# The sums over later keys as 0/1 products in the rounded format, joined over the heads, one unit later

## The chip, the cores and the metric

The kernel runs on one core of a Trainium2 chip. Times are device microseconds of one execution. Below, TensorE is PE in the profile's rows (its weight loads PEld), VectorE is DVE, ScalarE is ACT, GpSimd is POOL and SyncE, which issues most DMAs, is SP.

## The reference

A first block (three mixers, then a convolved feed-forward) is followed by a second block of two layers. Each of these layers has a feed-forward, three mixers with gates, and another feed-forward, on 256 tokens of width 1024. The change concerns one mixer, the stick-breaking attention of 4 heads of 64:

```python
def stick_breaking_attention(q, k, v):          # per block of 128 queries
    z = jnp.einsum('bhqd,bhkd->bhqk', qb, kf)
    mask = key_pos[None, :] < q_pos[:, None]
    log_beta = jax.nn.log_sigmoid(z)
    log_fail = jnp.where(mask, log_beta - z, 0.0)
    after = lax.cumsum(log_fail, axis=3, reverse=True) - log_fail
    w = jnp.where(mask, jnp.exp(log_beta + after), 0.0)
    return jnp.einsum('bhqk,bhkd->bhqd', w, vf)
```

`after` is, for a query and a key, the sum of `log_fail` over all later keys.

## The kernel before

All weights stream from memory in units of 128x2048 numbers, one after the other. SP loads a unit into a ring of three (`raw`). ScalarE makes a rounded copy `whi` of it (`split_act`, line 565) and VectorE the rest `wlo = raw - whi` (`split_dve`, line 579), for the unit three further on; each has four slots. TensorE multiplies in the rounded format (fp32r, `FR` in the code), with three products for one: high by high, high by low, low by high (`mm3`, lines 658 to 660). So a fp32 result comes out of products with two parts of each operand.

The mixers of a second-block layer are 30 units (`UNITS2`), and each engine has one program in which the units follow in order; the small work of the mixers is put between units by hand. An engine's program is strictly in order, and engines wait for one another by semaphores. `make_plan` lists every piece of TensorE's work in order; TensorE raises `pe_done` after each, and others wait by `job_done`. The results of unit after unit are dealt in turn to three PSUM banks, p0, p1 and p2; a fourth, p3, and the four banks of `big` take the small work. Before TensorE writes a bank, `place_free` waits until its last result has been read (`p2_read` and the like).

What stands around the change, in unit order:

- Units 2, 3: queries and keys. Unit 4: their products `z`, in `big`. Units 5 to 7: ScalarE and VectorE make from them `B_z` (log_beta) and `C_z` (log_fail), each 4 heads x 384 columns, with keys on partitions: 256 queries for the first 128 keys, then 128 queries for the last 128 keys. GpSimd masks `C_z` (line 640) and raises `lf_ready`.
- Units 8, 9 (`rg0`, `rg1`, one 512-column bank for each 128 tokens, `tm_half`): ScalarE takes them with a Silu (line 1844). After unit 8 `pool_means`, after unit 9 `pool_mix` (job pl2, line 1346) and `sb_after` (job sa, lines 1303 to 1312). In ScalarE's program for unit 9 stand first the two copies of pl2 (line 1840), then the two Silus.
- `sb_after` makes the sums over later keys with plain fp32 products: for each head a 0/1 triangle (`after`) by the first 256 columns, a tile of ones by the last 128, and the triangle by the last 128. TensorE runs each fp32 product as two passes.
- VectorE then adds the sums to `B_z` (line 2504); ScalarE takes the exponential (line 1848); GpSimd masks it (line 642) and raises `w_ready`; `sb_out` (after unit 12) multiplies by the values.
- Units 10 and 11 (`ga00`, `ga01`, `tm_half`): a gate, which ScalarE takes with a Tanh (line 1815). Unit 10 starts a result in two banks and waits for both at its top (lines 749 to 751); unit 11 ends it. After unit 11 `ret_scores` uses `big`. Units 12 and 13 are `ga10`, `ga11`.

The line that puts the work of unit 9 in TensorE's program:

```python
                    if u == 9:
                        pool_mix()
                        sb_after()
```

Of the kernel before, what the change touches and what calls it, by code (L numbers as in the profile page):

```python
# [30 lines left out]
P = 128  # L31
TOK = 256
# [50 lines left out]
C1 = {}  # L83
_at = 0
for _n, _w in (("ident", P), ("g_mem", KD), ("g_mix", KD), ("inv_freq", DROPE // 2), ("lam_re", ST), ("lam_im", ST),
               ("log_dt", ST), ("steps", P), ("ones", P), ("causal", 3 * P), ("g_qa", 3), ("g_kva", 2),
               ("g_xq", 1), ("g_xk", 1), ("b_glu", 4), ("ssm_d", 4), ("g_ffn", KD), ("b_gate", 3 * KD),
               ("gq_nope", 1), ("gk_nope", 1), ("gq_rope", DROPE), ("gk_rope", DROPE),
               ("conv_b", 2 * NF), ("conv_w", 6 * NF)):
    C1[_n] = (_at, _w)  # L90
    _at += _w
# [75 lines left out]
def make_plan():  # L167
    plan = Plan()
    turn = [0]

    def part(name, layer):
        plan.add(name, f"p{turn[0] % 3}", layer)
        turn[0] += 1

    def small(name, place, layer):
        plan.add(name, place, layer)

    def norm(tag, layer):
        for c in range(KD // 2):
            small(f"{tag}T{c}", None, layer)  # L180

    def early(after, cs):

        if after:
            for c in cs:
                small(f"{after[0]}U{c}", None, after[1])

    def ffn(tag, layer, u0, after):
        names = [("A0", "p0"), ("B0", "p1")]
        for i in range(1, NI):  # L190
            names += [(f"A{i}", "p0"), (f"B{i}", "p1")]
            if i < NI - 2:
                names.append((f"D{i - 1}", None))
        names += [(f"D{NI - 3}", None), (f"D{NI - 2}", None), (f"D{NI - 1}", "big")]
        for n, (name, place) in enumerate(names):
            if name == f"D{NI - 2}":
                small(f"{tag}D{NI - 1}t1a", None, layer)
                small(f"{tag}D{NI - 1}t1", None, layer)
            if place == "big":
                early(after, (0,))  # L200
                small(tag + name + "t0a", None, layer)
                early(after, (1,))
            small(tag + name, place, layer)
            plan.unit_end[(u0 + n, layer)] = tag + name

    def mix_job(j, layer, after):

        if j == "wou2":
            small("wot1a", None, layer)
            small("wot1", None, layer)  # L210
        if j == "wo":
            early(after, range(2))
            small(j, "big", layer)
            return True
        return False

    def layer(l):
        turn[0] = 0
        norm("f1", l)
        ffn("f1", l, 0, ("m", l))  # L220
        for c in (0, 1):
            small(f"mT{c}", None, l)
        part("rv1", l)
        for c in (2, 3):
            small(f"mT{c}", None, l)
        for u in range(U_MIX2):
            for j in UNITS2[u]:
                if mix_job(j, l, ("f2", l)):
                    pass
                elif j[-2:] in ("u0", "u1", "u2") or j[:2] == "mt":  # L230
                    small(j, None, l)
                else:
                    part(j, l)
                plan.unit_end[(U_FFN + u, l)] = j
            for j, place in {4: [("z", "big")], 5: [("pq", "p3")], 6: [("pk", "p3")], 8: [("pl1", "p3")],
                             9: [("pl2", "p3"), ("sa", "big")], 11: [("rs", "big")], 12: [("pv", "p3")],
                             13: [("ry", "big")], 19: [("rt", "big")]}.get(u, []):
                small(j, place, l)
        norm("f2", l)
        ffn("f2", l, U_FFN + U_MIX2, ("f1", l + 1) if l + 1 < LAYERS else None)  # L240

    norm("mem", None)
    turn[0] = 0
    for u in range(U_MIX1):
        if u == 11:
            small("cs", "big", None)
        for j in UNITS1[u]:
            if mix_job(j, None, ("f0", None)):
                pass
            elif j in ("kv", "qa"):  # L250
                small(j, "big", None)
            elif j[-2:] in ("u0", "u1", "u2"):
                small(j, None, None)
            elif j == "mv1":
                small(j, "p3", None)
            elif u < 7:
                part(j, None)
            else:

                small(j, f"p{turn[0] % 2}", None)  # L260
                turn[0] += 1
            plan.unit_end[(u, None)] = j
        for j, place in {2: [(f"xT{c}", None) for c in range(KD // 2)], 4: [("kT", "big")], 5: [("bT", "big")], 6: [("ssq", "p3"), ("xs", "big")], 9: [("xp", "big")],
                         10: [("xo", "big")], 24: [("tq0", "big")], 25: [("sc0", "big")],
                         26: [("tq1", "big")], 27: [("sc1", "big")], 28: [("pt0", "big")],
                         29: [("pv0", "p3"), ("pt1", "big")], 30: [("pv1", "p3")]}.get(u, []):
            small(j, place, None)
        if u == 6:
            turn[0] = 0
        for n, j in enumerate(S5_IN.get(u, [])):  # L270
            small(f"bu{j}", "p3" if n == 0 else "p2" if u < 10 else "b3", None)
        for j in S5_OUT.get(u, []):
            small(f"cy{j}", "p2" if j % 4 == 3 else None, None)
    norm("f0", None)
    ffn("f0", None, U_MIX1, ("f1", 0))

    for l in range(LAYERS):
        layer(l)
    return plan
# [29 lines left out]
def build_program(nc, ws, c1_d, c2_d, lc_d, bc_d, x_d, mem_d, pos_d, gfin_d, out_d):  # L309
    plan = make_plan()  # L310
    with ExitStack() as ctx:
# [17 lines left out]

        b_hi = sb("b_hi", [P, KD, TOK], FR)  # L330
        b_lo = sb("b_lo", [P, KD, TOK], FR)
        x = sb("x_rows", [P, T, D])
        c1 = sb("c1", [P, NC1])
        lc = sb("lc", [P, NLC])
# [60 lines left out]
        def small(n):  # L395
# [69 lines left out]
        strict4 = col2("strict").unsqueeze(1).to_broadcast([P, 4, 3 * P])  # L465
        A_z, C_z, B_z, D_z = (area(a, 1536).rearrange("p (h c) -> p h c", h=4)
                              for a in (GT, GT + 1536, W + 4608, MG))
        sbq, sbk, sbv = area(R, 512), area(R + 512, 512), area(R + 1024, 512)
        rq, rk, rt = area(R + 1536, 512), area(R + 2048, 512), area(R + 2560, 512)
        rv = area(R + 3072, 1024).rearrange("p (t n) -> p t n", t=T)  # L470
# [184 lines left out]
        def _(pe):  # L655
# [622 lines left out]
            for l in range(LAYERS):  # L1278
# [23 lines left out]

                def sb_after():

                    pe.wait_ge(S("lf_ready"), l + 1)
                    place_free(pe, "sa", l)
                    for h in range(SBH):
                        pe.matmul(big[:, h, 0:TOK], col2("after"), C_z[:, h, 0:TOK], start=True, stop=False)
                        pe.matmul(big[:, h, P:TOK], ones, C_z[:, h, TOK:3 * P], start=False, stop=True)
                        last = pe.matmul(big[:, h, TOK:3 * P], col2("after"), C_z[:, h, TOK:3 * P], start=True,  # L1310
                                         stop=True)
                    fin(last)

                def sb_out():
                    pe.wait_ge(S("w_ready"), l + 1)
# [54 lines left out]
                for u in range(U_MIX2):  # L1370
# [26 lines left out]
                        pool_means()  # L1397
                    if u == 9:
                        pool_mix()
                        sb_after()  # L1400
                    if u == 11:
                        ret_scores()
# [10 lines left out]
        def _(act):  # L1413
# [375 lines left out]
            layer_constants(0)  # L1789
            ffn(U_MIX1, None, "f0", conv=True)  # L1790

            for l in range(LAYERS):

                def layer_gain(name):
# [9 lines left out]
                for u in range(U_MIX2):  # L1804
# [28 lines left out]
                    if u == 8:  # L1833

                        act.wait_ge(S("rk_rot"), l + 1)
                        evac("pl1", rt, l, src=pb["p3"][:, :])
                    if u == 9:
                        job_done(act, "pl2", l)
                        for c in range(2):
                            ins = copy(b_hi[:, 2 + c, :], pb["p3"][:, c * TOK:(c + 1) * TOK], lcol("pool_scale", c))  # L1840
                        ins.then_inc(S("pl_hi"), 1)
                        for t in range(T):
                            job_done(act, f"rg{t}", l)
                            act.activation(rg[:, t * 512:(t + 1) * 512], bank(f"rg{t}", l)[:, :], ACT.Silu)\
                               .then_inc(read_sem(f"rg{t}", l), 1)
# [30 lines left out]
        def _(dve):  # L1876
# [580 lines left out]
            for l in range(LAYERS):  # L2457
# [23 lines left out]
                for u in range(U_MIX2):  # L2481
# [9 lines left out]
                    if u == 7:  # L2491
# [3 lines left out]
                        step(stt(B_z, z, 0.0, A_z, ALU.min, ALU.subtract))  # L2495
                        tt(C_z, B_z, z, ALU.subtract).then_inc(read_sem("z", l), 1)
                    if u == 9:
                        dve.wait_ge(S("pl_hi"), l + 1)
                        for c in range(2):
                            ins = stt(b_lo[:, 2 + c, :], pb["p3"][:, c * TOK:(c + 1) * TOK], lcol("pool_scale", c),  # L2500
                                      b_hi[:, 2 + c, :].bitcast(F32), ALU.mult, ALU.subtract)
                        ins.then_inc(read_sem("pl2", l), 1)
                        job_done(dve, "sa", l)
                        tt(B_z, B_z, big[:, :, 0:3 * P], ALU.add).then_inc(read_sem("sa", l), 1)
                    if u == 11:
                        job_done(dve, "rs", l)
                        tt(D_z, big[:, :, 0:3 * P], decay, ALU.mult).then_inc(read_sem("rs", l), 1)
# [288 lines left out]
```

## Time and profile before

| | |
|---|---|
| time, median of 3 runs | 1581.9 us (1581.02 to 1582.23) |
| span of the profiled execution | 1579.9 us |
| median less that span (the page lists no own time of the execution beside its span) | 2.0 us |
| TensorE busy | 1563.3 us (99%) |
| VectorE busy | 1098.9 us (70%) |
| ScalarE busy | 862.8 us (55%) |
| GpSimd busy | 97.5 us (6%) |
| granted TensorE clock, mean | 1.000 |
| moved by DMA | 305.36 MB, 193 GB/s |

An engine is busy in the table while any of its instructions runs; matmuls overlap, so the duration of one (0.39 us for 512 columns) is longer than its distance to the next. The distance between starts in the timeline is the cost.

### The profile page before, as it was taken

What the parts mean: (1) busy time and instruction counts of PE and PEld (TensorE: products, weight loads), DVE (VectorE), ACT (ScalarE), POOL (GpSimd) and SP (SyncE); (2) the same over time, 40 slices, a digit from 0 to 9 for tenths busy, and PEclk for the clock granted to TensorE, in tenths of its full rate; (3) what the DMA queues carried; (4) which work ended last, traced back from release to release, by engine and by line L of the source; (5) the groups of instructions that cost most, each with busy time, mean ns of one, the idle gap of its engine ahead of it and who ended that gap; (6) DMA issues with size and microseconds to landing.
All of it is one profiled execution on the core that took longest, in us unless ns stands there. A gap on an engine that the chain in (4) does not pass through costs nothing.

```text
span 1579.9 us, 22509 instructions
## 1 busy us (share of the span) xinstructions
PE 1563.3 (99%) x9026; PEld 1362.7 (86%) x9026; DVE 1098.9 (70%) x1396; ACT 862.8 (55%) x1002; POOL 97.5 (6%) x92
## 2 busy tenths in 40 slices
PE   9999999999999999999999999999999999999998
PEld 7988898888888888898889888888888988888887
DVE  7889767787877666654667666676666547676665
ACT  8877574665575444555446444554445544464443
POOL 1135200000000000010100000000000101000000
PEclk9999999999999999999999999999999999999999
DMA  7889956455457555453544555355554535545552
GB/s 305 258 225 281 283 170 242 146 204 189 184 166 259 189 187 187 167 180 133 204 182 162 202 188 206 139 213 205 177 194 162 185 144 186 187 173 213 182 191 80
DMA packets 43679, 305.36 MB, mean 193 GB/s; under 512 B 4928, under 2 KB 5312, under 8 KB 7360
## 3 DMA queue, kind: packets, MB, share of 16 engines
q1 hardware_dynamic: 39696, 279.61, 49.0%
q0 software_dynamic: 2880, 20.97, 6.5%
q10 hardware_dynamic: 1008, 3.41, 0.6%
q8 instruction: 71, 1.16, 0.3%
q14 instruction: 24, 0.20, 0.0%
HBM read 302.93 MB, written 1.05 MB: 192 GB/s over the span
## 4 chain that ended last, share of the span: by engine, by line
PE 88%; DVE 5%; DMA 3%; ACT 2%; issue 1%; SPq 0%; POOL 0%; POOLq 0%; ACTq 0%; DVEq 0%
PE pairs L879 22%; PE pairs L886 11%; PE pairs L658 8%; PE pairs L660 8%; PE pairs L659 8%; PE big L658 7%; PE big L660 7%; PE big L659 7%; PE pairs L900 2%; DMA wlo<-weights 2%; DVE wlo L579 1%; DVE ar L1881 1%; PE pairs L908 1%; DVE ar L1889 1%; PE big L709 1%
## 5 line engine op out<-in xcount | busy, mean ns | idle before, releaser
L579 DVE TENSOR_TENSOR wlo<-raw,whi 128x2048 fp32r<-128x2048 f32 x239 | 548.0, 2303 | 186.3 <-ACT whi L565 184.1
L565 ACT ACTIVATE whi<-raw 128x2048 fp32r<-128x2048 f32 x259 | 492.7, 1910 | 127.1 <-PE big L660 74.1
L879 PE MATMUL pairs<-h_both,whi 128*128 128x512 f32 x1600 | 407.7, 392 | 0.4 <-DVE wlo L579 0.3
L879 PEld LDWEIGHTS pairs<-h_both,whi 128*128 128x128 f32 x1600 | 290.4, 189 | 53.1 <-DVE wlo L579 1.3
L1419 ACT ACTIVATE ar<-pairs 128x512 f32<-128x512 f32 x137 | 81.3, 595 | 276.7 <-PE pairs L879 224.0
L886 PEld LDWEIGHTS pairs<-h_both,wlo 128*128 128x128 f32 x1600 | 218.3, 190 | 15.6
L886 PE MATMUL pairs<-h_both,wlo 128*128 128x256 f32 x1600 | 223.1, 282 | 0.0
L658 PE MATMUL big<-whi,b_hi 128*128 128x512 f32 x452 | 177.5, 393 | 0.5 <-DVE wlo L579 0.4
L660 PE MATMUL big<-whi,b_lo 128*128 128x512 f32 x452 | 176.2, 390 | 0.0
L659 PE MATMUL big<-wlo,b_hi 128*128 128x512 f32 x452 | 175.9, 389 | 0.0
L1881 DVE TENSOR_TENSOR ar<-pairs,ar 128x512 f32<-128x512 f32 (+1 forms) x124 | 90.7, 732 | 98.3 <-ACT ar L1419 89.1
L658 PE MATMUL pairs<-h_both,whi 128*128 128x256 f32 (+1 forms) x432 | 125.3, 290 | 5.1 <-DMA wlo<-weights 5.1
L659 PE MATMUL pairs<-h_both,whi 128*128 128x256 f32 (+1 forms) x432 | 122.1, 283 | 0.0
L660 PE MATMUL pairs<-h_both,wlo 128*128 128x256 f32 (+1 forms) x432 | 122.1, 283 | 0.0
L658 PE MATMUL pairs<-whi,h_both 128*128 128x512 f32 (+1 forms) x320 | 120.7, 377 | 0.0
L660 PE MATMUL pairs<-whi,h_both 128*128 128x512 f32 (+1 forms) x320 | 117.8, 368 | 0.0
L659 PE MATMUL pairs<-wlo,h_both 128*128 128x512 f32 (+1 forms) x320 | 117.8, 368 | 0.0
L660 PEld LDWEIGHTS big<-whi,b_lo 128*128 128x128 f32 x452 | 84.9, 188 | 18.3
L658 PEld LDWEIGHTS big<-whi,b_hi 128*128 128x128 f32 x452 | 85.0, 188 | 17.5 <-DVE wlo L579 1.2
L659 PEld LDWEIGHTS big<-wlo,b_hi 128*128 128x128 f32 x452 | 84.9, 188 | 17.6
L658 PEld LDWEIGHTS pairs<-h_both,whi 128*128 128x128 f32 (+1 forms) x432 | 82.0, 190 | 9.9 <-DMA wlo<-weights 7.8
L594 POOL TENSOR_TENSOR sm<-sm 128x1 f32<-128x1 f32 (+4 forms) x26 | 25.9, 997 | 1026.6 <-DVE sm L1889 932.3
(257 smaller groups left out, 2085.9 us busy)
## 6 DMA issues: line engine op xcount, KB each, us to landing
raw<-weights SPq DMA_DIRECT2D x262, 1024.0 KB, 4.8
wlo<-weights POOLq DMA_DIRECT2D x20, 1024.0 KB, 14.8
ar<-consts ACTq DMA_DIRECT2D x1, 2112.0 KB, 11.3
ar<-mem SPq DMA_DIRECT2D x2, 512.0 KB, 5.4
raw<-weights SPq DMA_DIRECT2D x4, 256.0 KB, 5.9
x_rows<-x SPq DMA_DIRECT2D x1, 1024.0 KB, 10.5
ar<-ssm_bc SPq DMA_DIRECT2D x1, 512.0 KB, 13.5
ar<-g_final ACTq DMA_DIRECT2D x1, 512.0 KB, 3.6
```

The costliest lines, as they stand in the source:

```text
L565: act.activation(whi[:, slot(u), :], raw[:, u % RING, :], ACT.Copy).then_inc(S("hi_done"), 1)
L579: dve.tensor_tensor(wlo[:, slot(u), :], raw[:, u % RING, :], whi[:, slot(u), :].bitcast(F32), ALU.subtract)\
L594: nc.gpsimd.tensor_tensor(dst, src, neg_half[:, 0:n], ALU.pow).then_inc(S(done), 1)
L658: pe.matmul(out, s[0], m[0], start=start, stop=False)
L659: pe.matmul(out, s[0], m[1], start=False, stop=False)
L660: return pe.matmul(out, s[1], m[0], start=False, stop=stop)
L709: last = pe.transpose(bank_of(j), xs[:, t, j * P:(j + 1) * P], ident)
L879: return pe.matmul(out, w(k, l, (half * KD + kk) * P, P)[0], h_both[:, kk, :, :].rearrange("p a t -> p (a t)"), start=kk == 0, stop=kk == ...
L886: pe.matmul(out[:, 0:TOK], w(k, l, (half * KD + kk) * P, P)[1], h_hi[:, kk, :], start=False, stop=False)
L900: pe.matmul(out[:, :, t * P:(t + 1) * P], w(k0 + par, l, (half * KD + kk) * P, P)[0], h_both[:, kk, :, t * P:(t + 1) * P], start=t == 1 an ...
L1419: return act.activation(dst, src, ACT.Copy, scale=scale)
L1881: return dve.tensor_tensor(out, a, b, op)
```

## The change

`sb_after` works in the rounded format. ScalarE makes once a tile `tri`: the 0/1 triangle and a column of ones (both are exact in that format); the tile of ones is read from the one column by broadcast, and the constant `ones` shrinks from 128 columns to 1. In each layer, in unit 9, ScalarE makes rounded copies of `C_z` (`lf0_hi`: first 256 columns of each head, `lf1_hi`: last 128) and VectorE the rests (`lf0_lo`, `lf1_lo`), in parts of `b_hi` and `b_lo` that are not in use then. A product takes two heads of 256 columns, or four heads of 128, in one bank; high and low parts add up in PSUM. `sb_after` and VectorE's add move from unit 9 to unit 10 (`sb_after` after unit 10's products); ScalarE's exponential stays in unit 10. VectorE's add becomes two.

```diff
--- before.py
+++ after.py
@@ -83,7 +83,7 @@
 C1 = {}
 _at = 0
 for _n, _w in (("ident", P), ("g_mem", KD), ("g_mix", KD), ("inv_freq", DROPE // 2), ("lam_re", ST), ("lam_im", ST),
-               ("log_dt", ST), ("steps", P), ("ones", P), ("causal", 3 * P), ("g_qa", 3), ("g_kva", 2),
+               ("log_dt", ST), ("steps", P), ("ones", 1), ("causal", 3 * P), ("g_qa", 3), ("g_kva", 2),
                ("g_xq", 1), ("g_xk", 1), ("b_glu", 4), ("ssm_d", 4), ("g_ffn", KD), ("b_gate", 3 * KD),
                ("gq_nope", 1), ("gk_nope", 1), ("gq_rope", DROPE), ("gk_rope", DROPE),
                ("conv_b", 2 * NF), ("conv_w", 6 * NF)):
@@ -233,7 +233,7 @@
                     part(j, l)
                 plan.unit_end[(U_FFN + u, l)] = j
             for j, place in {4: [("z", "big")], 5: [("pq", "p3")], 6: [("pk", "p3")], 8: [("pl1", "p3")],
-                             9: [("pl2", "p3"), ("sa", "big")], 11: [("rs", "big")], 12: [("pv", "p3")],
+                             9: [("pl2", "p3")], 10: [("sa", "big")], 11: [("rs", "big")], 12: [("pv", "p3")],
                              13: [("ry", "big")], 19: [("rt", "big")]}.get(u, []):
                 small(j, place, l)
         norm("f2", l)
@@ -329,6 +329,7 @@
 
         b_hi = sb("b_hi", [P, KD, TOK], FR)
         b_lo = sb("b_lo", [P, KD, TOK], FR)
+        tri = sb("tri", [P, P + 1], FR)
         x = sb("x_rows", [P, T, D])
         c1 = sb("c1", [P, NC1])
         lc = sb("lc", [P, NLC])
@@ -465,6 +466,9 @@
         strict4 = col2("strict").unsqueeze(1).to_broadcast([P, 4, 3 * P])
         A_z, C_z, B_z, D_z = (area(a, 1536).rearrange("p (h c) -> p h c", h=4)
                               for a in (GT, GT + 1536, W + 4608, MG))
+        lf0_hi, lf0_lo = b_hi[:, 4:8, :], b_lo[:, 4:8, :]
+        lf1_hi, lf1_lo = (b[:, 0:2, :].rearrange("p a t -> p (a t)").rearrange("p (h t) -> p h t", h=4)
+                          for b in (b_hi, b_lo))
         sbq, sbk, sbv = area(R, 512), area(R + 512, 512), area(R + 1024, 512)
         rq, rk, rt = area(R + 1536, 512), area(R + 2048, 512), area(R + 2560, 512)
         rv = area(R + 3072, 1024).rearrange("p (t n) -> p t n", t=T)
@@ -1302,14 +1306,18 @@
 
                 def sb_after():
 
-                    pe.wait_ge(S("lf_ready"), l + 1)
+                    pe.wait_ge(S("tri_in"), 2)
+                    pe.wait_ge(S("lf_lo"), l + 1)
                     place_free(pe, "sa", l)
-                    for h in range(SBH):
-                        pe.matmul(big[:, h, 0:TOK], col2("after"), C_z[:, h, 0:TOK], start=True, stop=False)
-                        pe.matmul(big[:, h, P:TOK], ones, C_z[:, h, TOK:3 * P], start=False, stop=True)
-                        last = pe.matmul(big[:, h, TOK:3 * P], col2("after"), C_z[:, h, TOK:3 * P], start=True,
-                                         stop=True)
-                    fin(last)
+                    for c in range(2):
+                        out = big[:, c, :].rearrange("p (h t) -> p h t", h=2)
+                        heads = slice(2 * c, 2 * c + 2)
+                        for lf0, lf1, start in ((lf0_hi, lf1_hi, True), (lf0_lo, lf1_lo, False)):
+                            pe.matmul(out, tri[:, 0:P], lf0[:, heads, :], start=start, stop=False)
+                            pe.matmul(out[:, :, P:], tri[:, P:].to_broadcast([P, P]), lf1[:, heads, :], start=False, stop=not start)
+                    out = big[:, 2, :].rearrange("p (h t) -> p h t", h=4)
+                    pe.matmul(out, tri[:, 0:P], lf1_hi, start=True, stop=False)
+                    fin(pe.matmul(out, tri[:, 0:P], lf1_lo, start=False, stop=True))
 
                 def sb_out():
                     pe.wait_ge(S("w_ready"), l + 1)
@@ -1397,6 +1405,7 @@
                         pool_means()
                     if u == 9:
                         pool_mix()
+                    if u == 10:
                         sb_after()
                     if u == 11:
                         ret_scores()
@@ -1789,6 +1798,9 @@
             layer_constants(0)
             ffn(U_MIX1, None, "f0", conv=True)
 
+            act.wait_ge(S("c2_in"), 16)
+            copy(tri[:, 0:P], col2("after")).then_inc(S("tri_in"), 1)
+            copy(tri[:, P:], ones).then_inc(S("tri_in"), 1)
             for l in range(LAYERS):
 
                 def layer_gain(name):
@@ -1835,6 +1847,9 @@
                         act.wait_ge(S("rk_rot"), l + 1)
                         evac("pl1", rt, l, src=pb["p3"][:, :])
                     if u == 9:
+                        act.wait_ge(S("lf_ready"), l + 1)
+                        copy(lf0_hi, C_z[:, :, 0:TOK])
+                        copy(lf1_hi, C_z[:, :, TOK:]).then_inc(S("lf_hi"), 1)
                         job_done(act, "pl2", l)
                         for c in range(2):
                             ins = copy(b_hi[:, 2 + c, :], pb["p3"][:, c * TOK:(c + 1) * TOK], lcol("pool_scale", c))
@@ -2495,13 +2510,20 @@
                         step(stt(B_z, z, 0.0, A_z, ALU.min, ALU.subtract))
                         tt(C_z, B_z, z, ALU.subtract).then_inc(read_sem("z", l), 1)
                     if u == 9:
+                        dve.wait_ge(S("lf_hi"), l + 1)
+                        low(lf0_lo, C_z[:, :, 0:TOK], lf0_hi)
+                        low(lf1_lo, C_z[:, :, TOK:], lf1_hi).then_inc(S("lf_lo"), 1)
                         dve.wait_ge(S("pl_hi"), l + 1)
                         for c in range(2):
                             ins = stt(b_lo[:, 2 + c, :], pb["p3"][:, c * TOK:(c + 1) * TOK], lcol("pool_scale", c),
                                       b_hi[:, 2 + c, :].bitcast(F32), ALU.mult, ALU.subtract)
                         ins.then_inc(read_sem("pl2", l), 1)
+                    if u == 10:
                         job_done(dve, "sa", l)
-                        tt(B_z, B_z, big[:, :, 0:3 * P], ALU.add).then_inc(read_sem("sa", l), 1)
+                        v = "p (h t) -> p h t"
+                        tt(B_z[:, :, 0:TOK], B_z[:, :, 0:TOK], bigf[:, 0:1024].rearrange(v, h=4), ALU.add)
+                        tt(B_z[:, :, TOK:], B_z[:, :, TOK:], big[:, 2, :].rearrange(v, h=4), ALU.add)\
+                            .then_inc(read_sem("sa", l), 1)
                     if u == 11:
                         job_done(dve, "rs", l)
                         tt(D_z, big[:, :, 0:3 * P], decay, ALU.mult).then_inc(read_sem("rs", l), 1)
```

## Rows read from the trace of the kernel before

**Rows 1.** Waits of TensorE: waited for, us in total, times, longest.

```profile
PE pairs L658 <- DMA wlo<-weights: 5.5, 7, 1.6
```

**Rows 2.** Windows: start:end, length, busy us of each engine (count), clock, DMA share, GB/s.

```profile
0.00:10.00 10.00, 8.15 (x32) 6.25 (x33) 3.24 (x9) 4.89 (x10) 2.19 (x8) 1.00 0.79 268
...
660.00:830.00 170.00, 170.00 (x949) 146.31 (x948) 100.72 (x74) 82.21 (x72) 13.59 (x5) 1.00 0.51 184
```

**Rows 3.** Timeline of TensorE around the sums, layer 0: start us, us, engine, line.

```profile
711.44 0.59 PE L1308 MATMUL big<-ar 128*128 128x256 f32 x2
...
714.73 0.39 PE L1310 MATMUL big<-ar 128*128 128x128 f32 x2
714.87 0.48 PE L658 MATMUL pairs<-whi,h_both 128*128 128x512 f32 x1
715.19 0.40 PE L659 MATMUL pairs<-wlo,h_both 128*128 128x512 f32 x1
```

**Rows 4.** Timeline of TensorE in the feed-forward of the first second-block layer.

```profile
478.05 2.00 PE L879 MATMUL pairs<-h_both,whi 128*128 128x512 f32 x8
479.89 1.11 PE L886 MATMUL pairs<-h_both,wlo 128*128 128x256 f32 x8
480.84 2.00 PE L879 MATMUL pairs<-h_both,whi 128*128 128x512 f32 x8
```

**Rows 5.** Timeline of ScalarE, units 9 to 11 of layer 0.

```profile
711.64 0.84 ACT L1419 ACTIVATE b_hi<-pairs,lc 128x256 fp32r<-128x256 f32 x2 [4.08 <-PE pairs L1346]
712.50 1.28 ACT L1844 ACT_TABLE_LOAD   x1
713.79 1.08 ACT L1844 ACTIVATE ar<-pairs 128x512 f32<-128x512 f32 x2
...
716.70 1.28 ACT L1848 ACT_TABLE_LOAD   x1
717.99 1.49 ACT L1848 ACTIVATE ar<-ar 128x1536 f32<-128x1536 f32 x1
...
723.33 0.60 ACT L1815 ACTIVATE ar<-pairs 128x512 f32<-128x512 f32 x1 [0.74 <-PE pairs L660]
```

**Rows 6.** Timeline of the same place in layer 1.

```profile
1269.70 1.08 ACT L1844 ACTIVATE ar<-pairs 128x512 f32<-128x512 f32 x2
...
1271.10 0.40 PE L659 MATMUL pairs<-wlo,h_both 128*128 128x512 f32 x1
```

**Rows 7.** Timeline of a TensorE wait for VectorE, in block 1's feed-forward.

```profile
296.62 2.29 DVE L579 TENSOR_TENSOR wlo<-raw,whi 128x2048 fp32r<-128x2048 f32 x1
...
298.97 0.50 PE L658 MATMUL big<-whi,b_hi 128*128 128x512 f32 x1 [0.43 <-DVE wlo L579]
...
299.31 0.39 PE L659 MATMUL big<-wlo,b_hi 128*128 128x512 f32 x1
```

**Rows 8.** Groups by line and shape: count, busy us, mean ns of one, idle before.

```profile
L565 ACT ACTIVATE whi<-raw 128x2048 fp32r<-128x2048 f32 x259 | 492.7, 1910 | 127.1 <-PE big L660 74.1 <-PE pairs L660 44.8 <-DMA raw<-weights 8.1
...
L1881 DVE TENSOR_TENSOR b_lo<-big,b_hi 128x1024 fp32r<-128x1024 f32 x2 | 2.4, 1218 | 0.0
...
L1419 ACT ACTIVATE b_hi<-ar 128x1024 fp32r<-128x1024 f32 x2 | 2.1, 1048 | 0.0
```

**Rows 9.** Timeline of GpSimd and VectorE, layer 0.

```profile
702.66 5.49 POOL L640 TENSOR_TENSOR ar<-ar 128x1536 f32<-128x1536 f32 x1 [52.02 <-DVE ar L1881]
...
712.51 0.88 DVE L1889 SCALAR_TENSOR_TENSOR b_lo<-pairs,lc,b_hi 128x256 fp32r<-128x256 f32 x2 [2.22 <-ACT b_hi L1419]
...
727.66 1.76 DVE L1881 TENSOR_TENSOR ar<-big,ar 128x1536 f32<-128x1536 f32 x1 [2.44 <-PE big L1287]
```

**Rows 10.** Timeline of ScalarE at the end of block 1.

```profile
456.40 0.63 ACT L1747 ACTIVATE ar<-x_rows 128x512 f32<-128x512 f32 x1 [0.58 <-DVE x_rows L1889]
```

**Rows 11.** Timeline of TensorE at the launch.

```profile
1.75 3.78 PE L973 MATMUL pairs<-s5c 128*128 128x256 f32 x8 [1.75 <-POOL s5c L586]
...
6.44 1.89 PE L973 MATMUL pairs<-s5c 128*128 128x256 f32 x8
```

## The prediction

> **What bounds the kernel now.** I read the busy times first (the table above): TensorE 99% of the span, VectorE 70%. The waits of TensorE come next; the largest line holds 5.5 us in seven places, on weights that arrive by DMA [rows 1], and all of these lie ahead of the second mixers. The window over the mixers of the first layer then shows TensorE busy 170.00 of 170.00 us at a granted clock of 1.00, its upper level of 2.4 GHz [rows 2]. So in this stretch TensorE's own work sets the end: a product saved there is saved whole, an idle microsecond is lost whole, and work on the other engines costs nothing until TensorE waits for it. The question is therefore whether the move opens a wait that the trace of before has covered.
>
> **What the fp32 sums cost today.** In layer 0 they run from 711.44 to the end of the last L1310 pair, which starts at 714.73 and is two passes of 0.11 us (the line of pairs before and after it is spaced so): 714.95, that is 3.51 us [rows 3]. Unit 10 follows without a gap; its second product starts at 715.19, and I use this as its mark, since the first after another kind of product is shown a little early.
>
> **What the new sums cost.** Ten products a layer: for each of two pairs of heads a triangle of 512 columns and a row of ones of 256, each for the high and the low part, then two of 512 for the second tile. The rounded format's rates stand in the feed-forward: eight products of 512 columns take 478.05 to 479.89, 0.230 us each, and eight of 256 take 479.89 to 480.84, 0.119 us each, with a new weight tile for every one [rows 4]. So 6 x 0.230 + 4 x 0.119 = 1.86 us. No row shows a weight tile read by broadcast from one column. Below, it costs nothing, since the load hides under the product before it as in [rows 4]; above, I let each of the four small products take as long as a large one, 10 x 0.230 = 2.30 us. I take 1.86, as the loads of an ordinary tile hide. Taken alone the products save 3.51 - 1.86 = 1.65 us a layer, 3.3 us in both.
>
> **What the move uncovers.** The sums stood between pool_mix, at the end of unit 9, and unit 10. Now unit 10 (first half of ga0) is issued straight after pool_mix, and tm_half waits at its top for both banks, ga00 and ga01. The plan deals three banks in turn (rv1 has p0, rv0 p1, then sbq, sbk, rq, rk, sbv, up, rg0, rg1, ga00, ga01): ga01 takes p2, which rg0 has just filled. ScalarE empties rg0 with the Silu of L1844, but stands in its own order behind the two pl2 copies, which wait for pool_mix (711.64), and behind a table load of 1.28 us: the first of the two Silus starts at 713.79 [rows 5] and, at the 0.60 us of one instruction of this shape (the row at 723.33; the pair overlaps to 1.08), ends at 714.39. In before that fell inside the sums, 0.48 us ahead of unit 10's start at 714.87 [rows 3], and cost nothing. In after TensorE has nothing ahead of the wait but pool_mix, which ends at 711.44, so it stands some 3 us. Layer 1 is the same: the Silus start at 1269.70, the first ends at 1270.30, and unit 10's second product starts at 1271.10 [rows 6].
>
> From a release to the product there is a row: a split ends at 296.62 + 2.29 = 298.91, TensorE starts at 298.97, its second product at 299.31 [rows 7]. So unit 10's second product comes at 714.39 + 0.06 + 0.34 = 714.79, against 715.19: unit 10 starts only 0.40 us earlier than before, where taking the sums away would have let it start 3.51 us earlier. Of what was removed, 3.11 us become idle time and start-up. In layer 1 it is 1270.70 against 1271.10, 0.40 again. Bounds: the idle time is nothing if ScalarE were done by 711.4, and 0.1 us more if the release takes longer than the row.
>
> **What is added ahead of it, and what hides it.** ScalarE: in unit 9 it now waits for lf_ready ahead of the pl2 copies, then makes two rounded copies, 1.05 us for 1024 elements [rows 8] and half that plus a little, 0.6, for 512. GpSimd's mask runs from 702.66 for 5.49 us, to 708.15 [rows 9]; the copies so end near 709.9, and ScalarE was idle 4.08 us until 711.64 [rows 5]. Slack 1.7 us. Were that cover gone, each microsecond would go straight onto the Silu and the path. VectorE: two low parts, 1.22 us [rows 8] and about 0.7 for half as many elements, follow its split; it was idle 2.22 us until 712.51, where it waits for pl_hi [rows 9], so they end at 712.2. Behind them wait the pool low parts, not needed before unit 19. TensorE's wait on lf_lo (712.2) is over long before it reaches the sums near 720.
>
> **What is late behind it.** Unit 10's 24 products end near 720.0, the sums at 721.9. VectorE adds in two parts, 1.22 [rows 8] and 0.7 us, to 723.9. ScalarE queues split, gates and all behind the Exp that waits for these: its table load started at 716.70, before the add of before was over, so it is not held by the wait [rows 5]. The Exp (1.49 us) ends at 725.4 instead of 719.5; then a split of 1.91 us [rows 8] and the gate of ga00, which moves from 723.33 to about 727.3, done by 727.9. Who needs that? Unit 12 needs ga00's bank. It follows ret_scores, whose end let VectorE go at 727.66 [rows 9]; later by 1.46 us that is 729.1: 1.2 us of slack. GpSimd's second mask, if as long as the first, ends near 731; sb_out, its reader, stands behind unit 12's 24 products, after 734. VectorE's split of unit 14 falls some 5 us later, to about 730, and TensorE reaches that unit two units after 729, past 740. SP's transfer into the ring slot that this split frees starts as much later, for a unit three further on. POOL's own queue holds nothing else before unit 15. None is late, so I cost them at nothing.
>
> **Once.** Two copies for tri go into ScalarE's order at the end of the feed-forward of block 1: about 0.4 and 0.2 us, where ScalarE was idle 0.58 us before the squares at 456.40 [rows 10]. Nothing, at most 0.1 us. The transfer of the first constants shrinks; nothing waits for it. Addresses of later tiles move by a few hundred bytes; no row tells what that does, and I charge nothing.
>
> **Sum.** Per layer 1.86 - 0.40 = +1.46 us (sums put back at the end of unit 10, less the earlier start of unit 10); two layers +2.9 us. The profiled span is 1579.9 us, so 1582.8; the median of the runs, 1581.9, lies 2.0 us above the span, and with the same around it I forecast **1584.8 us**, +0.18%. About 0.2% (3.2 us) is what a measurement of this kernel can tell from no change, so this sits just under that line.
>
> **The rivals.**
>
> *The clock falls in the new gap* (16 in 100). Nowhere in this trace is TensorE idle for 3 us; the longest single wait on a DMA is 1.6 us [rows 1]. The only products at half rate are those at launch: the first eight L973 take 3.78 us, a later eight 1.89 [rows 11], though the granted clock of that stretch reads 1.00 [rows 2]. If the gap makes TensorE start again like that, a layer loses another 1.89 us: 1586.7 if in one layer, 1588.6 in both. Against it: the mean granted clock is 1.000 with all of today's waits in it. The Trainium skill, "TensorE: Matmul & The Clock Gate", section "HAM oscillation — how this bites in real kernels", speaks against this change: waits between bursts of products can drop the engine to half rate, paid again at each return. By that rule the time would come out at this rival's; the trace has no gap of this size and cannot say.
>
> *The bank is free in time and only the cheaper products count* (8 in 100): 1581.9 - 3.3 = 1578.6. One thing decides: when rg0's Silu ends. The change breaks even if it ends 1.46 us earlier than its row, and gains in full at 3.1 us earlier. Even without the table load (1.28 us) it would not break even; for it speaks only that I may have misread the order.
>
> *The added work on ScalarE delays the Silu* (4 in 100): if lf_ready comes over 1.7 us late, every further microsecond is two in the end; at 1 us, 1586.8.
>
> *The broadcast tile is slow* (2 in 100): 0.44 us a layer more, 1585.7.
>
> **How the numbers follow.** The main case has 70 in 100; its own range is 1584.0 to 1585.8, and with a spread of the runs of about 0.6 us either way three in ten of it lie over the line of 3.2 us. Slower by over 0.2%: 0.3 x 70 + 16 + 4 = 41; within 0.2%: 0.7 x 70 + 2 = 51; faster by over 0.2%: 8. The range leaves out the gain (8) and the top of the clock case with both layers hit (about 6): 1583.4 to 1588.0.
>
> **What would show it.** In after: TensorE idle about 3 us before unit 10 in each layer, released by ScalarE's L1844 line; no idle time before the sums; ten products there within 1.9 us; the Exp some 6 us later with nothing on TensorE waiting for it; a granted clock of 1.00 through the gap. Wrong would be: no idle time there (then it is faster), products at twice 0.23 us after the gap (then it is near 1588), or a new wait before unit 12 or sb_out.

## The result, and the profile after

The changed kernel takes 1588.6 us (median of 5 runs, 1587.06 to 1588.91), the kernel before 1581.9 us (5 runs, 1581.02 to 1584.09): a ratio of 1.0038, 95% interval [1.0027, 1.0049]. It is 0.38% slower, and the interval does not reach 1. The profiled executions span 1586.8 us and 1579.9 us. By the ratio that is 1587.9 us beside the time shown before, just inside the top of the range (1588.0); the median itself is 0.6 us above it. The likeliest case was 1584.8 us. What came is the rival in which the clock falls in both layers, which gave 1588.6. Two single executions far off all the others, 1918.02 us of the format alone and 3138.99 us of the wait in front of its own tile, are left out of the ratios below.

TensorE's waits in the kernel after. Columns: engine and line that waits, what ended the wait, us in total, times, longest.

```profile
PE pairs L662 <- ACT ar L1859: 5.9, 2, 2.9
PE pairs L662 <- DMA wlo<-weights: 5.1, 7, 1.5
```

The first line is new: two waits of 2.9 us, one in each layer, on ScalarE's Silu (line 1859 here, 1844 before). The waits on weights answer to [rows 1].

TensorE's timeline at the same place of layer 0 as [rows 3] (start us, us, engine, line; in brackets the idle time ahead and what ended it). The whole execution lies 0.33 us later here than that of before, a shift from stages ahead of the mixers.

```profile
710.91 1.02 PE L1354 MATMUL pairs<-ar,lc 128*128 128x256 f32 x4
714.86 0.47 PE L662 MATMUL pairs<-whi,h_both 128*128 128x512 f32 x1 [2.93 <-ACT ar L1859]
715.17 0.41 PE L663 MATMUL pairs<-wlo,h_both 128*128 128x512 f32 x1
715.40 0.60 PE L664 MATMUL pairs<-whi,h_both 128*128 128x512 f32 x1
715.80 0.63 PE L662 MATMUL pairs<-whi,h_both 128*128 128x512 f32 x1
716.23 0.63 PE L663 MATMUL pairs<-wlo,h_both 128*128 128x512 f32 x1
...
718.36 0.61 PE L662 MATMUL pairs<-whi,h_both 128*128 128x512 f32 x1
718.79 0.42 PE L663 MATMUL pairs<-wlo,h_both 128*128 128x512 f32 x1
719.04 0.40 PE L664 MATMUL pairs<-whi,h_both 128*128 128x512 f32 x1
...
722.03 0.39 PE L1316 MATMUL big<-b_hi,tri 128*128 128x512 f32 x1
722.25 0.28 PE L1317 MATMUL big<-b_hi,tri 128*128 128x256 f32 x1
...
723.66 0.39 PE L1320 MATMUL big<-b_lo,tri 128*128 128x512 f32 x1
723.89 0.39 PE L662 MATMUL pairs<-whi,h_both 128*128 128x512 f32 x1
```

Three things are to be seen. After pool_mix (line 1354) TensorE stands for 2.93 us until the Silu is done. Then the second and the third product are 0.23 us apart, but from 715.40 to 718.79 they start 0.43 us apart, and from 718.79 on 0.23 us again. Last, the sums stand behind unit 10, from 722.03 to 723.89, 1.86 us, with no idle time ahead of them and with 0.22 us for 512 columns and 0.12 us for 256.

The windows over both layers give the granted clock beside it. Columns as in [rows 2]: start:end, length, busy us of TensorE, its weight load, VectorE, ScalarE and GpSimd, granted clock, DMA share, GB/s.

```profile
711.90:714.86 2.96, 0.03 (x1) 0.03 (x1) 1.30 (x3) 2.86 (x5) 0.00 (x0) 1.00 0.82 324
714.86:718.80 3.94, 3.94 (x11) 3.11 (x12) 1.77 (x1) 3.42 (x3) 0.00 (x0) 0.57 0.02 6
718.80:724.00 5.20, 5.20 (x26) 4.35 (x25) 0.53 (x1) 0.00 (x0) 0.00 (x0) 1.00 0.56 202
1274.06:1278.70 4.64, 4.64 (x13) 3.66 (x14) 2.29 (x1) 3.42 (x3) 0.00 (x0) 0.63 0.00 0
```

Behind the gap the granted clock is 0.57 of full speed over 3.94 us, that is its lower level, 1.2 GHz, for nearly all of it, and in layer 1 0.63 over 4.64 us. TensorE is "busy" throughout: the loss shows in no wait and only in the distance of the products. From the second product (715.17) to the first of the sums (722.03) 6.86 us pass for 23 products; at the 0.227 us of later pairs they would take 5.2. The clock costs about 1.65 us.

ScalarE, as in [rows 5]:

```profile
708.46 1.58 ACT L1428 ACTIVATE b_hi<-ar 128x1024 fp32r<-128x1024 f32 x2 [0.61 <-POOL ar L644]
711.97 0.84 ACT L1428 ACTIVATE b_hi<-pairs,lc 128x256 fp32r<-128x256 f32 x2 [1.92 <-PE pairs L1354]
712.82 1.28 ACT L1859 ACT_TABLE_LOAD   x1
714.12 1.09 ACT L1859 ACTIVATE ar<-pairs 128x512 f32<-128x512 f32 x2
...
725.94 1.49 ACT L1863 ACTIVATE ar<-ar 128x1536 f32<-128x1536 f32 x1 [7.64 <-DVE ar L1896]
```

The added rounded copies end at 710.04, and ScalarE still has 1.92 us to wait for pool_mix: they are hidden. The chain that holds TensorE is pool_mix, two copies, table load, Silu, as before; only its cover is gone. The Exp starts at 725.94, 7.64 us after the work ahead of it, and no new wait of TensorE behind it appears in the list.

Per layer I measure from the start of pool_mix to ret_out's first product (line 1356 before, 1364 after). It was 710.58 to 740.30 before; after it is 710.91 to the row

```profile
743.82 0.38 PE L1364 MATMUL big<-ar 128*128 128x128 f32 x2
```

so 29.72 us have become 32.91: +3.19 a layer, and +3.19 again in layer 1 (1270.11 to 1303.02, against 1266.49 to 1296.21). Together that is 6.38 of the 6.9 us by which the spans differ; 0.33 of the rest is there ahead of the first pool_mix (710.91 against 710.58), and this part differs from one execution to the next. In the experiments below "per layer" is this distance against before.

### The profile page after: what moved, and what is told of

It reads as the page before. It is cut to its first block, busy times and chain, and to the rows that moved or that the text cites. A ratio compares the mean times of both kernels' runs of the same rounds, so it can differ in the third digit from the quotient of the medians.

```text
span 1586.8 us, 22465 instructions
## 1 busy us (share of the span) xinstructions
PE 1564.3 (99%) x8998; PEld 1361.2 (86%) x8998; DVE 1105.3 (70%) x1402; ACT 865.2 (55%) x1008; POOL 97.3 (6%) x92
## 4 chain that ended last, share of the span: by engine, by line
PE 87%; DVE 5%; DMA 4%; ACT 3%; issue 1%; SPq 0%; POOL 0%; POOLq 0%; ACTq 0%; DVEq 0%
PE pairs L883 22%; PE pairs L890 11%; PE pairs L662 8%; PE pairs L664 8%; PE pairs L663 8%; PE big L662 7%; PE big L664 7%; PE big L663 7%; DMA wlo<-weights 3%; PE pairs L904 2%; DVE wlo L583 1%; PE pairs L912 1%; DVE ar L1896 1%; DVE ar L1904 1%; PE big L713 1%
```

## The experiments

The theory, T1: unit 10 stands 2.93 us at the bank that the Silu empties, and the gap lets the clock fall. Rivals: T2, the rounded sums with their copies cost the time themselves; T3, the slow products come from what the other engines and transfers do at that moment, not from the gap.

**The format without the move.** The sums of after in the place that they had before, ahead of unit 10 (removed lines with -, added ones with +, ... for lines left out):

```
-                             9: [("pl2", "p3")], 10: [("sa", "big")],
+                             9: [("pl2", "p3"), ("sa", "big")],
...
                     if u == 9:
                         pool_mix()
-                    if u == 10:
                         sb_after()
```

and the same for VectorE's add. 

> The rounded sums, but back ahead of unit 10 as in before. Theory 1 (unit 10 waits for rg0's bank, and TensorE then runs at half clock): the sums fill most of the gap. TensorE waits about 0.9 us for the low parts (they end near 712.3 where pool_mix ends at 711.4), runs the sums for 1.86 us to about 714.2, and unit 10 starts 0.3 to 0.4 us earlier than in before, still let go by the Silu of rg0. No stretch at half clock. 1580.9 to 1581.9 us. Theory 2 (the rounded sums and their copies themselves cost the time, wherever they stand): near 1588.

It took 1581.75 us, ratio 0.9999 [0.999, 1.0008]; per layer -0.29 us. T2 is out. Its TensorE waits, and its timeline at the sums:

```profile
PE big L1316 <- issue: 1.0, 2, 0.5
...
PE pairs L662 <- ACT ar L1858: 0.7, 2, 0.3
```

```profile
711.05 1.02 PE L1354 MATMUL pairs<-ar,lc 128*128 128x256 f32 x4
712.57 0.47 PE L1316 MATMUL big<-b_hi,tri 128*128 128x512 f32 x1 [0.49 <-issue]
...
714.27 0.39 PE L1320 MATMUL big<-b_lo,tri 128*128 128x512 f32 x1
715.01 0.47 PE L662 MATMUL pairs<-whi,h_both 128*128 128x512 f32 x1 [0.35 <-ACT ar L1858]
```

The sums take 1.65 us less than in fp32, and 1.36 of that is given back in two short waits and their start-up: unit 10 cannot start sooner, because the Silu ends when it did before. So with the cheaper sums the bank, and not the sums, sets unit 10's start in the old order too.

**The Silu first.** The changed kernel, with ScalarE's order in unit 9 turned round (`rg_silu(t)` waits for the bank of tile t and takes its Silu):

```
+                        rg_silu(0)
                         act.wait_ge(S("lf_ready"), l + 1)
                         copy(lf0_hi, C_z[:, :, 0:TOK])
                         copy(lf1_hi, C_z[:, :, TOK:]).then_inc(S("lf_hi"), 1)
+                        rg_silu(1)
                         job_done(act, "pl2", l)
...
-                        for t in range(T):
-                            job_done(act, f"rg{t}", l)
-                            act.activation(rg[...], bank(f"rg{t}", l)[:, :], ACT.Silu)
```

> The changed kernel, with ScalarE's order in unit 9 changed: Silu of rg0, rounded copies, Silu of rg1, and only then the two pl2 copies. Theory 1: rg0's bank is free near 709.5 (split ends 707.6, table load 1.28 us, Silu 0.6), before pool_mix ends at 711.4; no idle time ahead of unit 10, clock 1.00, and the cheaper sums count whole: 3.3 us under before, 1578.2 to 1579.2 us. Theory 2: no better than 1588.

1579.1 us, ratio 0.9981 [0.9972, 0.999]; per layer -1.60 us, the products' full 1.65 less 0.05. ScalarE there:

```profile
708.12 1.28 ACT L1852 ACT_TABLE_LOAD   x1
709.41 0.60 ACT L1852 ACTIVATE ar<-pairs 128x512 f32<-128x512 f32 x1
```

The Silu ends at 710.01, ahead of pool_mix (711.15 here), so the bank is free when unit 10 comes to it; no wait on the Silu's line is left among TensorE's waits. The window there:

```profile
711.10:714.00 2.90, 2.90 (x14) 2.42 (x14) 2.49 (x4) 2.65 (x5) 0.00 (x0) 1.00 0.65 203
```

TensorE is busy for the whole of it at full clock. The move and the format are sound; the order of ScalarE was what they met. This version beats both kernels, the kernel before by 0.19%.

**The order alone.** Both Silus ahead of the two pl2 copies in the kernel before, with its fp32 sums. 

> The kernel before with only ScalarE's order changed in unit 9: both Silus ahead of the two pl2 copies. Theory 1: nothing waits for them there, since the fp32 sums cover the bank until 714.9; no change, 1581.3 to 1582.5 us. If the order were worth something of itself, it would show here, and the gain of the kernel with the Silu first would not belong to the sums.

1581.89 us, ratio 1.0001 [0.9992, 1.001]; per layer 0.00. As long as fp32 sums cover the Silu, an earlier Silu is worth nothing. So the 1.6 us a layer of the version above are neither of the order nor of the format by itself (-0.29): they need both. Whether they need the move as well is not shown: no run has the rounded sums in their old place with the Silu first.

**The wait in front of its own tile.** The changed kernel, where unit 10, like every unit that starts such a pair of results, waits for each bank only ahead of the products that write it:

```
-                for t in range(T):
-                    if half == 0:
-                        place_free(pe, name + str(t), l)
...
                     for t in range(T):
                         job = name + str(t)
+                        if half == 0 and qs[0] == 0:
+                            place_free(pe, job, l)
```

> The changed kernel, but a unit's half waits for each of its two banks only in front of that bank's products, for all such units. Theory 1: unit 10's first 12 products (bank p1, long free) run right after pool_mix for 2.75 us, to 714.2, and only then TensorE waits some 0.2 to 0.3 us for rg0's bank. Clock 1.00. Each layer loses 0.3 of the 1.65 us that the sums save: 1578.8 to 1579.8 us. If TensorE waited for something other than rg0's bank, the gap of 3 us would stay and the time be near 1588.

1580.29 us, ratio 0.9988 [0.998, 0.9997], 0.5 over the top of what was expected: per layer -1.19 where I had -1.35, and the profiled execution was 0.8 us late ahead of the mixers. The twelve products of ga00 run inside the gap, from 712.07 on; the first of ga01 then starts 0.49 us after the one before it, and not 0.23:

```profile
712.07 0.58 PE L662 MATMUL pairs<-whi,h_both 128*128 128x512 f32 x1
...
714.78 0.39 PE L664 MATMUL pairs<-whi,h_both 128*128 128x512 f32 x1
715.27 0.50 PE L662 MATMUL pairs<-whi,h_both 128*128 128x512 f32 x1
```

The wait that held 5.9 us is no longer on the list of TensorE's waits; of line 662 it still has, behind the waits on weights:

```profile
PE pairs L662 <- issue: 0.7, 1, 0.7
PE pairs L662 <- DVE wlo L1895: 0.5, 1, 0.5
```

This places the wait at ga01's bank, and at nothing else that unit 10 needs.

**The gap filled.** The changed kernel with dummy products of 512 columns (tri by h_both into a place of `big` that is overwritten later) ahead of unit 10, twelve of them:

```
+                    if u == 10:
+                        pe.wait_ge(S("tri_in"), 2)
+                        place_free(pe, "sa", l)
+                        for _ in range(12):
+                            pe.matmul(big[:, 3, :], tri[:, 0:P], h_both[...], start=True, stop=True)
```

> The changed kernel with 12 products of 512 columns (12 x 0.23 = 2.7 us) put into the gap ahead of unit 10; their result is read by nobody. Unit 10 still waits for the same Silu. Theory 1: the clock stays at 1.00, unit 10's products come every 0.23 us from the first, and each layer gets back 1.65 us of the 3.16 it lost: 1584.9 to 1585.7 us. Theory 3 (the slow products come from ScalarE and VectorE reading and writing beside them, and not from the gap): they stay at 0.43 us for some 3 us, 1588.6 or more.

1585.47 us, ratio 1.002 [1.0012, 1.0029]; per layer +1.57.

```profile
711.59 3.10 PE L1384 MATMUL big<-h_both,tri 128*128 128x512 f32 x12
714.87 0.47 PE L662 MATMUL pairs<-whi,h_both 128*128 128x512 f32 x1 [0.19 <-ACT ar L1865]
```

```profile
714.90:719.00 4.10, 4.10 (x18) 3.41 (x19) 1.95 (x1) 3.40 (x3) 0.00 (x0) 1.00 0.00 0
```

Unit 10 starts at the same moment as in the kernel after (714.87 and 714.86), with ScalarE busy alike (3.40 and 3.42 us) and as little DMA, but the granted clock stays at 1.00: useless work on TensorE makes the kernel 3.1 us faster than the changed one, and all eleven executions (1584.78 to 1586.08) are shorter than any of the kernel after. T3 is out. What remains, +1.57 a layer, is the forecast's main case (+1.46) to 0.11 us.

**Half and a quarter of the filling.** Six and three dummy products. 

> The changed kernel with 6 products (1.4 us) instead of 12 in the gap, which leaves about 1.5 us idle ahead of unit 10. Theory 1 says that the length of the gap decides: waits of 1.3 to 1.5 us elsewhere in these runs left the clock at 1.00 in some and were followed by half clock in one, so either is possible here: without a fall 1585 to 1586 us, with one in each layer 1588.3 to 1589. Theory 3 (slow because of the neighbours' accesses) expects the slow products whatever fills the gap.

> The changed kernel with three dummy products of 512 columns (0.7 us together) in the gap ahead of unit 10: about 2.2 us of idle time are left of 2.93. If the clock falls only after a gap of the full length, the time is 1585 to 1586, as with 1.5 us left (1585.55) and with 0.2 us left (1585.47). If a gap of this length is enough in both layers, it is 1588.3 to 1589, the changed kernel's own time; in some executions or in one layer only, about 1587.

With six, 1.55 us of idle time are left; 1585.55 us, ratio 1.0023 [1.0013, 1.0032], per layer +1.57, full clock in both layers. With three, 2.24 us are left; 1586.88 us (6 runs, 1586.76 to 1588.35), ratio 1.0033 [1.0021, 1.0046]. Its two layers differ:

```profile
711.00:714.66 3.66, 1.42 (x8) 0.90 (x6) 2.01 (x4) 2.87 (x5) 0.00 (x0) 1.00 0.74 284
714.66:718.60 3.94, 3.94 (x17) 3.27 (x18) 1.76 (x1) 3.43 (x3) 0.00 (x0) 1.00 0.02 6
1268.60:1272.24 3.64, 1.40 (x7) 0.88 (x6) 2.00 (x4) 2.86 (x5) 0.00 (x0) 1.00 0.76 288
1272.24:1276.90 4.66, 4.66 (x14) 3.70 (x15) 2.29 (x1) 3.43 (x3) 0.00 (x0) 0.63 0.00 0
```

The same program, the same gap and the same work behind it, but 17 products in 3.94 us at a clock of 1.00 in layer 0, and 14 in 4.66 us at 0.63 in layer 1. Per layer that is +1.57 and +3.16, so within one execution the fall costs 1.59 us. So the third of the expected outcomes, about 1587, is what came.

**The move without the format.** The kernel before, its fp32 sums behind unit 10 (`if u == 10:` ahead of `sb_after()` and of VectorE's add, and the job sa in unit 10 of the plan). 

> The kernel before with the sums moved behind unit 10's products, still plain fp32 and with no copies. Theory 1: the same gap of 2.9 us and the same stretch at half clock as in the changed kernel (unit 10 starts 0.35 us earlier, then loses 1.65 us), and the fp32 sums' 3.51 us put back: +4.8 us a layer, 1590.9 to 1591.9 us. Theory 2 (the rounded sums and their copies cost the time): 1581.9, no change.

> The kernel before with its plain fp32 sums behind unit 10 once more, for a second profile. The first one had the 2.93 us gap in both layers and a granted clock of 1.00, at 1588.26 us, while its other four times were 1590.1 to 1594.2. If these are falls of the clock after the gap, a slower execution shows the products behind the gap 0.43 us apart in one or both layers, 1.65 us each; if the clock stays at 1.00 there in a slower execution too, the spread comes from elsewhere.

1592.98 us (5 runs, 1588.26 to 1594.2), ratio 1.0068 [1.0054, 1.0081], 1.1 us over what was expected. Its profiled execution is the shortest of the five, 1588.26 us. It has the gap, and yet

```profile
711.40:714.60 3.20, 0.27 (x3) 0.03 (x1) 0.88 (x2) 2.87 (x5) 0.00 (x0) 1.00 0.99 328
714.60:719.30 4.70, 4.70 (x21) 3.90 (x22) 2.29 (x1) 3.43 (x3) 0.00 (x0) 1.00 0.01 3
1270.55:1273.74 3.19, 0.27 (x2) 0.03 (x1) 0.88 (x2) 2.86 (x5) 0.00 (x0) 1.00 0.85 326
1273.74:1278.50 4.76, 4.76 (x21) 3.95 (x22) 2.29 (x1) 3.43 (x3) 0.00 (x0) 1.00 0.01 2
```

the clock is 1.00 behind it in both layers; per layer it costs +3.21, the fp32 sums put back (3.51) less the earlier start of unit 10. The second profile, at 1590.46 us, has one fall in the mixers, in layer 0, and another near 125 us, behind a DMA wait (a granted clock of 0.50 from 125 to 131 us):

```profile
125.70 0.58 PE L658 MATMUL pairs<-h_both,whi 128*128 128x256 f32 x1 [2.88 <-DMA wlo<-weights]
```

```profile
715.29:719.90 4.61, 4.61 (x14) 3.67 (x15) 2.29 (x1) 3.42 (x3) 0.00 (x0) 0.66 0.03 9
1275.95:1280.60 4.65, 4.65 (x21) 3.84 (x22) 2.29 (x1) 3.43 (x3) 0.00 (x0) 1.00 0.01 4
```

So the fall is hit or miss. The record lists the mean granted clock of the five executions: 0.999, 0.997, 0.996, 0.995 and 0.994, in the order of their times (1588.26, 1590.06, 1592.98, 1593.41 and 1594.2 us). So the longer ones ran at a lower clock. Where in them it fell is not shown, as only the first has a trace; two falls behind the gaps would come to 1591.6 us, so the three longest need others too, as the one near 125 us may be.

**The changed kernel again.** 

> The changed kernel once more, for a second profile. If the gap of 2.93 us is always followed by half clock, the trace shows the slow products in both layers again and the span is near 1586.8 us. If it is hit or miss, as the sums moved alone suggested (same gap, clock 1.00), a layer without it is 1.65 us shorter and the span is about 1585.1 (one) or 1583.5 (both).

1586.78 us, span 1585.0, with the gap of 2.93 us in both layers:

```profile
714.60:718.60 4.00, 4.00 (x12) 3.17 (x13) 1.83 (x1) 3.42 (x3) 0.00 (x0) 0.65 0.02 6
1273.84:1278.50 4.66, 4.66 (x21) 3.84 (x22) 2.29 (x1) 3.43 (x3) 0.00 (x0) 1.00 0.01 4
```

One fall in place of two, and a span shorter by 1.8 us, of which 1.60 arise in layer 1, where the clock stayed up, and the rest lies ahead of the mixers. The price of a fall is measured here within one and the same program.

## Why the prediction was right or wrong

**What the sums cost: right.** 1.86 us forecast, 1.86 measured; the tile read by broadcast costs nothing (256 columns 0.12 us, as in [rows 4]). The bound of 2.30 us is out.

**What the move uncovers: right.** I put the second product of unit 10 0.40 us earlier than before. It comes at 715.17, which is 714.84 without the shift of 0.33 ahead of the mixers: 0.35 earlier. The wait is on the Silu, at ga01's bank, as the release of [rows 7] and the order of [rows 5] had it; the Silu first and the wait ahead of its own tile each take it away.

**What hides the added work: right.** ScalarE's copies left 1.92 us of idle time where I had 1.7. The Exp comes 7.64 us after the work ahead of it, the gate and splits follow, and TensorE waits for none of them at unit 12 or sb_out. The two copies for tri are not seen in any wait.

**The sum without the clock: right.** +1.46 a layer forecast; +1.57 measured wherever the clock stays up (gap filled, half filled). The times of those, 1585.47 and 1585.55, are 0.7 us over the forecast of 1584.8; 0.2 of it is the two layers, and the rest lies outside the two measured stretches.

**The clock: the step that failed.** I gave 16 in 100 to the rival that the clock falls in the gap, "the mean granted clock is 1.000 with all of today's waits in it" being my ground against it. Those waits were at most 1.6 us [rows 1], and gaps of 1.55 us ahead of unit 10 left the clock alone as well; but the new gap is 1.8 times as long as the longest of them, so that row said nothing of it. Nor was 1.000 more than one execution: others of the same kernel list mean clocks down to 0.997. What the runs showed in its place: behind a gap of 2.93 us the clock falls often but not always, and a fall costs 1.65 us (the rival had 1.89, from the products at launch of [rows 11]). Two falls, 3.3 us, are the difference between what was forecast and what came: 1584.8 + 3.3 = 1588.1, and 0.5 us from the other terms. So two things are luck. The range holds the 1587.9 us by 0.1, and only because its top left room for a part of this rival, while the main case with its 70 in 100 did not come. And the rival's 1588.6 is met to the tenth because its two falls were 0.5 us too dear and the rest of the sum 0.5 us too cheap. The Trainium skill, "TensorE: Matmul & The Clock Gate", section "HAM oscillation — how this bites in real kernels", has waits between bursts drop the engine to half rate, paid at each return. The traces agree with the fall (0.57 and 0.63 of full clock behind the gaps), and not with each: the same gap in the same program was also followed by 1.00.

**The other rivals.** The bank was not free in time, and the time of that rival, 1578.6, is close to what one gets by making it so: 1579.1. Neither the added work on ScalarE nor the broadcast tile played a part.

## What to carry to other kernels

When work is moved out from between two steps, ask what that work was covering on the other engines: here a Silu that stood last in ScalarE's order, behind copies that wait for the same TensorE. A gap on an otherwise busy TensorE costs its length and can cost slow products behind it too, which no list of waits shows: look at the distance of the products and the granted clock behind each new gap. Look for what holds the bank before counting on a cheaper product: turning ScalarE's order round took the changed kernel from 1588.6 to 1579.1 us, and the wait in front of the one tile that needs it to 1580.3. Where a gap has to stay, filling it with useless products gave back 3.1 us.

## What was not expected

At the lengths met here, the length of the gap alone does not decide whether the clock falls. Per gap ahead of unit 10, over the profiled executions: 2.93 us, a fall in 4 of 8 (kernel after 2 of 2, again 1 of 2, the move alone 0 of 2 and 1 of 2); 2.24 us, 1 of 2; 1.55 us, 0 of 2; filled, 0 of 2. Behind DMA waits near 125 us it fell after 2.88 us, after 2.33 us (gap filled, a clock of 0.50 over 125 to 128 us) and also after 1.50 us in the kernel with the format alone:

```profile
124.93 0.38 PE L662 MATMUL pairs<-h_both,whi 128*128 128x256 f32 x1 [1.50 <-DMA wlo<-weights]
```

```profile
125.00:128.00 3.00, 3.00 (x18) 3.00 (x19) 2.93 (x4) 1.50 (x3) 1.93 (x3) 0.68 0.98 268
```

so a short wait is no safety by itself. (Ahead of this one TensorE ran eight small products of 32 rows, 122.30 to 123.4, so it differs from the gaps at unit 10 in more than length.) Waits of 1.40 us (the kernel with three dummy products) and 1.45 us (the Silu first) at the same place left the clock at 1.00. Nor has a fall one price: those of 2.33 and 2.88 us held half clock for some 6 us. What decides between a fall and none after the same gap stays open; the windows over the two gaps with three products, 711.00 to 714.66 and 1268.60 to 1272.24, are nearly alike. It follows that one profile does not tell what such a kernel takes: the first profile of the move alone had no fall, and its median is 4.7 us higher. The mean clock of an execution has to be read with care too: in the trace of before it is 0.83 over the last 1.9 us, where TensorE has no work left and a fall costs nothing.
